# The last stage in two passes over pairs of token tiles, each 1024x1024 projection as seven block products

**Profile.** One profiled execution on the slowest core, in us unless ns is written; L12 is line 12 of the kernel. 1 busy time (PEld: TensorE's weight loads), 2 busy tenths in 40 slices (PEclk: granted clock), 3 DMA queues, 4 the chain that ended last, 5 costly groups with the idle time before them and its releaser, 6 DMA issues. The chain is left out here.

```text
span 2567.7 us, 37923 instructions
## 1 busy us (share of the span) xinstructions
PE 2472.8 (96%) x13620; PEld 2158.5 (84%) x13620; DVE 1701.1 (66%) x3215; ACT 1196.3 (47%) x2438; POOL 380.1 (15%) x226
## 2 busy tenths in 40 slices
PE   6999999999999999999999999979999999999997
PEld 4779888888889888899999998867888888888886
DVE  7887788868886888388888886884343434343434
ACT  4343434343434443288888887973232323232322
POOL 0100000000000000000000000132535353535351
PEclk9999999999999999999999998989999999999998
DMA  3655265535653564666665547976444545444440
GB/s 128 210 158 159 101 206 168 160 111 191 183 138 129 188 178 123 200 201 201 209 197 181 171 135 258 323 221 133 120 116 119 116 119 116 118 117 120 115 110 25
DMA packets 352693, 402.52 MB, mean 157 GB/s; under 512 B 83856, under 2 KB 257056, under 8 KB 346784
## 3 DMA queue, kind: packets, MB, share of 16 engines
q1 hardware_dynamic: 348544, 390.34, 51.4%
q0 software_dynamic: 4000, 10.25, 1.2%
HBM read 265.50 MB, written 136.07 MB: 156 GB/s over the span
## 5 line engine op out<-in xcount | busy, mean ns | idle before, releaser
L1655 DVE TENSOR_TENSOR y_lo<-y_raw,y_hi 128x1024 fp32r<-128x1024 f32 x32 | 39.2, 1225 | 390.0 <-ACT y_hi L1152 390.0
L939 POOL DMA_DIRECT2D yb_d<-y_b x32 | 20.4, 637 | 1582.7 <-ACT y_b L1194 1573.5
L1555 DVE CUSTOM_DVE_ANT_0 prob<-psum,bias 128x640 f32<-128x640 f32 (+4 forms) x256 | 199.1, 778 | 74.8 <-issue 74.2
L1123 ACT ACTIVATE prob<-prob,small 128x640 f32<-128x640 f32 (+4 forms) x256 | 203.9, 797 | 62.1 <-DVE small L1555 62.1
L994 ACT ACTIVATE wop_hi<-w_raw 128x512 fp32r<-128x512 f32 x272 | 165.4, 622 | 132.8 <-DVE w_raw L1293 104.4
L1757 PE MATMUL psum<-xs_lo_b,wop_hi 128*128 128x512 f32 x528 | 206.2, 391 | 0.0
L1757 PE MATMUL psum<-wo_hi,y_hi 128*128 128x512 f32 x512 | 203.5, 397 | 2.2 <-DVE wo_lo L1650 1.5
L1571 DVE TENSOR_TENSOR pt_lo<-psum,pt_hi 128x640 fp32r<-128x640 f32 (+4 forms) x256 | 199.2, 778 | 4.1 <-ACT pt_hi L1132 4.1
L1757 PE MATMUL psum<-wo_lo,y_hi 128*128 128x512 f32 x512 | 200.5, 392 | 0.0
L1757 PE MATMUL psum<-wo_hi,y_lo 128*128 128x512 f32 x512 | 200.4, 391 | 0.0
L1757 PE MATMUL psum<-wg_hi,hT_hi 128*128 128x512 f32 x512 | 199.4, 390 | 0.0
(11 more groups left out here) (213 smaller groups left out, 6461.0 us busy)
## 6 DMA issues: line engine op xcount, KB each, us to landing
w_raw<-in_w_blocks SPq DMA_DIRECT2D x152, 256.0 KB, 4.2
qk_d<-stage_out SPq DMA_DIRECT2D x72, 512.0 KB, 4.5
v_d<-stage_out SPq DMA_DIRECT2D x64, 320.0 KB, 2.3
bq_d<-stage_out SPq DMA_DIRECT2D x64, 256.0 KB, 3.9
g_d<-stage_out SPq DMA_DIRECT2D x64, 256.0 KB, 2.3
ya_d<-y_a SPq DMA_DIRECT2D x128, 128.0 KB, 2.5
bq<-bq_d SPq DMA_DIRECT2D x32, 512.0 KB, 5.5
y_two<-ya_d SPq DMA_DIRECT2D x32, 512.0 KB, 4.7
```

Source lines behind the costliest of these rows:

```text
L939: pool.dma_start(yb_d[pair * P:pair * P + 4 * HEAD, t0:t0 + 4 * CHUNK].rearrange("(h d) t -> d h t", d=HEAD), y_b[y_rows(d), d % 2, :, :]) ...
L1123: act.activation(prob[:, r, NBW - n * P:NBW], prob[:, r, NBW - n * P:NBW], ACT.Exp, bias=a_low(r), scale=-1.0, accum_out=a_sum[:, s, t:t + ...
L1555: dve.tensor_tensor_reduce(out=prob[:, r, NBW - n * P:NBW].rearrange("p (a b) -> p a b", a=2), in0=psum[:, 0:2, 0:n * P // 2], in1=bias[:, ...
L1655: dve.tensor_tensor(y_lo[:, :, :], y_raw[:, s, :, :], y_hi[:, :, :].bitcast(f32), ALU.subtract).then_inc(y_split, 1)
```

**Old kernel.**

- three runs, median (lowest to highest): 2571.3 us (2571.18 to 2573.99)
- span of the profiled execution: 2567.7 us
- PE busy: 2472.8 us, 96%
- DVE busy: 1701.1 us, 66%
- ACT busy: 1196.3 us, 47%
- POOL busy: 380.1 us, 15%
- last stage in the trace: from about 1714 us to the end

**Computes.**

```python
ya = ya * jax.nn.silu(ag)
...
yb = yb * jax.nn.silu(bg)
mix = jnp.concatenate([ya, yb], axis=-1) @ w_out[i]              # 1024 x 1024
h = DN_ALPHA * x + mix
h = h + jax.nn.sigmoid(h @ w_ple_gate[i]) * (p[i] @ w_ple_proj[i])   # 1024 x 1024, 256 x 1024
x = layer_norm(h, ln_g[i], ln_b[i])
```

**Patch.** Pairs of 128-token tiles, 256 tokens, become the unit of the last stage, and it runs in two passes. The first pass makes the output projection of all 16 pairs and stores it to a DRAM scratch array; the second loads it, adds the residual, transposes h and does the gate projection, the embedding and the norm. In both passes the product of 256 tokens by 1024x1024 is cut in halves on all three sides and made as seven products of 128 x 512 by 512 x 512 instead of eight, with sums of token blocks before (four on VectorE) and sums of products after (seven on VectorE, and one copy on ScalarE). Of the seven weight blocks four are sums of blocks; GpSimd makes these for both weights while the chunked attention runs, and keeps them in DRAM. The split weights of one projection are in SBUF at a time, those of the gate replace the others block by block at the end of the first pass. The residual sum moves from VectorE to GpSimd, with x scaled by ScalarE first.

```diff
...
+            def load_w_block(m, b):
+
+                w = (w_out, w_gate)[m]
+                kh, ch, t = ((0, 0, None), (0, 0, 0), (0, 0, 1), (0, 0, 2), (0, 0, 3), (1, 0, None), (1, 1, None))[b]
+                src = (w[kh * HALF:kh * HALF + HALF, ch * HALF:ch * HALF + HALF].rearrange("(k p) n -> p k n", p=P)
+                       if t is None else wt_d[m, t])
+                sp.dma_start(w_in_block(b), src).then_inc(cw_loaded[b], 16)
...
+            def store_mix(p, r):
+                sp.dma_start(mix_d[(2 * p + r) * P:(2 * p + r + 1) * P, :], mst[:, r, :]).then_inc(mix_stored[r], 16)
...
+            for p in range(C_PAIRS):
+                last = p == C_PAIRS - 1
+                sp.wait_ge(blk_split, BLOCKS * p + BLOCKS)
+                if p + 3 < C_PAIRS:
+                    load_y(p + 3)
+                    sp.wait_ge(y_ready, p + 2)
+                    load_g(p + 3)
+                    sp.wait_ge(g_scaled, p + 3)
+                    load_r(p + 3)
+                if p + 2 == C_PAIRS:
+                    sp.wait_ge(y_ready, C_PAIRS)
+                if p + 2 >= C_PAIRS:
+                    load_mix(p + 2 - C_PAIRS)
+                    for r in range(2):
+                        load_x(p + 2 - C_PAIRS, r)
+                if p + 2 == C_PAIRS:
+                    load_p(0)
+                if last:
+                    for b in range(4):
+                        sp.wait_ge(block_done, BLOCKS * p + b + 1)
+                        load_w_block(1, b)
+                sp.wait_ge(part_summed, 7 * p + 5)
+                store_mix(p, 1)
+                if last:
+                    for b in range(4, BLOCKS):
+                        sp.wait_ge(block_done, BLOCKS * p + b + 1)
+                        load_w_block(1, b)
+                sp.wait_ge(part_summed, 7 * p + 7)
+                store_mix(p, 0)
...
+            def weight_sums(m, k, c):
+
+                n = 8 * m + 2 * k + c
+                w = (w_out, w_gate)[m]
+                for kh in range(2):
+                    row = kh * HALF + k * P
+                    pool.dma_start(wt_in[:, kh, :, :], w[row:row + P, :].rearrange("p (j h c) -> p j h c", h=2, c=256)[:, :, c, :]
+                                   ).then_inc(wt_loaded, 16)
+                pool.wait_ge(wt_loaded, 32 * n + 32)
+                if n > 0:
+                    pool.wait_ge(wt_stored, 16 * n)
+                w11, w12, w21, w22 = (wt_in[:, i // 2, i % 2, :] for i in range(4))
+                t3, t1, t2, t4 = (wt_out[:, i, :] for i in range(4))
+                pool.tensor_tensor(t3, w22, w12, ALU.subtract).then_inc(wt_summed, 1)
+                pool.tensor_tensor(t1, w12, w11, ALU.subtract).then_inc(wt_summed, 1)
+                pool.wait_ge(wt_summed, 4 * n + 2)
+                pool.tensor_tensor(t2, w22, t1, ALU.subtract).then_inc(wt_summed, 1)
+                pool.wait_ge(wt_summed, 4 * n + 3)
+                pool.tensor_tensor(t4, w21, t2, ALU.subtract).then_inc(wt_summed, 1)
+                pool.wait_ge(wt_summed, 4 * n + 4)
+                pool.dma_start(wt_d[m, :, :, k, c * 256:c * 256 + 256].rearrange("t p n -> p t n"), wt_out[:, :, :]
+                               ).then_inc(wt_stored, 16)
...
+            def y_join(p):
+                ys = yin[:, p % 3, :, :]
+                pool.wait_ge(yin_loaded[p % 3], 48 * (p // 3 + 1))
+                pool.tensor_tensor(ys[:, 4:8, :], ys[:, 0:4, :], ys[:, 4:8, :], ALU.add).then_inc(y_joined, 1)
+
+            def y_gate(p):
+                ys, gs = yin[:, p % 3, 4:12, :], g_c[:, p % 2, :, :]
+                pool.wait_ge(g_loaded[p % 2], 16 * (p // 2 + 1))
+                pool.wait_ge(r_loaded, 32 * p + 32)
+                pool.tensor_tensor(gs, gs, r_c[:, :, :], ALU.mult).then_inc(g_scaled, 1)
+                pool.wait_ge(y_joined, p + 1)
+                pool.wait_ge(g_scaled, p + 1)
+                pool.tensor_tensor(ys, ys, gs, ALU.mult).then_inc(y_ready, 1)
+
+            def join_h(p, r):
+                hs = hb[p % HB_SLOTS][:, r, :]
+                pool.wait_ge(mix_loaded[p % HB_SLOTS], 16 * (p // HB_SLOTS + 1))
+                pool.wait_ge(x_scaled, 2 * p + r + 1)
+                pool.tensor_tensor(hs, hs, xb[:, :], ALU.add).then_inc(h_done, 1)
...
+            def block_hi(q, b):
+
+                raw = {1: 1, 2: 2, 3: 3, 6: 4}.get(b)
+                if raw:
+                    act.wait_ge(blk_raw, 4 * q + raw)
+                    src = s4raw.rearrange("p (k t) -> p k t", t=P) if b == 6 else blk_sum[:, b, :, :]
+                elif q < C_PAIRS:
+                    act.wait_ge(y_ready, q + 1)
+                    src = y_block(q, *{0: (0, 0), 4: (1, 1), 5: (0, 1)}[b])
+                else:
+                    act.wait_ge(hT_done, 4 * (q - C_PAIRS) + {0: 3, 4: 2, 5: 4}[b])
+                    if b > 0:
+                        act.wait_ge(blk_raw, 4 * q + {4: 2, 5: 4}[b])
+                    src = t_block({0: 1, 4: 2, 5: 3}[b])
+                if q > 0:
+                    act.wait_ge(block_done, BLOCKS * (q - 1) + b + 1)
+                act.activation(blk_hi[:, b, :, :], src, ACT.Copy).then_inc(blk_hi_done, 1)
...
+            def token_sum(q, n):
+
+                b = (1, 2, 3, 6)[n]
+                if q > 0 and b < 6:
+                    dve.wait_ge(block_done, BLOCKS * (q - 1) + b + 1)
+                lo1, lo2, lo3 = (blk_sum[:, i, :, :] for i in (1, 2, 3))
+                if q < C_PAIRS:
+                    dve.wait_ge(y_ready, q + 1)
+                    a11, a12, a21, a22 = (y_block(q, i // 2, i % 2) for i in range(4))
+                else:
+                    p = q - C_PAIRS
+                    dve.wait_ge(a21_copied, p + 1)
+                    dve.wait_ge(hT_done, 4 * p + (3, 3, 3, 4)[n])
+                    a21, a11, a22, a12 = s4_blocks, t_block(1), t_block(2), t_block(3)
+                if n == 0:
+                    if q >= C_PAIRS:
+                        dve.wait_ge(blk_hi_done, BLOCKS * q + 1)
+                    dst, x0, x1, how = lo1, a11, a21, ALU.subtract
+                elif n == 1:
+                    dst, x0, x1, how = lo2, a21, a22, ALU.add
+                elif n == 2:
+                    dve.wait_ge(blk_raw, 4 * q + 2)
+                    dst, x0, x1, how = lo3, lo2, a11, ALU.subtract
+                else:
+                    dve.wait_ge(blk_raw, 4 * q + 3)
+                    if q == 0:
+                        dve.wait_ge(bprobsT_done, B_ALL)
+                    else:
+                        dve.wait_ge(blk_hi_done, BLOCKS * q)
+                    dst, x0, x1, how = s4_blocks, a12, lo3, ALU.subtract
+                dve.tensor_tensor(dst, x0, x1, how).then_inc(blk_raw, 1)
...
+            def block_lo(q, b):
+                dve.wait_ge(blk_hi_done, BLOCKS * q + b + 1)
+                if b in (1, 2, 3):
+                    src = blk_sum[:, b, :, :]
+                elif b == 6:
+                    dve.wait_ge(blk_raw, 4 * q + 4)
+                    src = s4_blocks
+                elif q < C_PAIRS:
+                    src = y_block(q, *{0: (0, 0), 4: (1, 1), 5: (0, 1)}[b])
+                else:
+                    src = t_block({0: 1, 4: 2, 5: 3}[b])
+                dve.tensor_tensor(blk_lo[:, b, :, :], src, blk_hi[:, b, :, :].bitcast(f32), ALU.subtract).then_inc(blk_split, 1)
+
+            def part_sum(q, n):
+
+                banks = gate_banks(q)
+                to = mst if q < C_PAIRS else sg
+                c11, c12, c21, c22 = (to[:, i // 2, i % 2 * HALF:i % 2 * HALF + HALF] for i in range(4))
+                p1_p4, p7_p3, p5, p6_p2 = (psum[:, bank, :] for bank in banks)
+                r = {1: 1, 3: 0}.get(n)
+                if r is not None and 0 < q < C_PAIRS:
+                    dve.wait_ge(mix_stored[r], 16 * q)
+                if r is not None and q > C_PAIRS:
+                    dve.wait_ge(h2_done, 2 * (q - C_PAIRS) - r)
+                if n == 0:
+                    dve.wait_ge(part_snapped, q + 1)
+                    dve.wait_ge(block_done, BLOCKS * q + 4)
+                    dst, x0, x1 = u2, s1, p6_p2
+                elif n == 1:
+                    dve.wait_ge(part_summed, 7 * q + 1)
+                    dst, x0, x1 = c21, u2, p7_p3
+                elif n == 2:
+                    dve.wait_ge(part_summed, 7 * q + 2)
+                    dst, x0, x1 = c22, c21, p5
+                elif n == 3:
+                    dst, x0, x1 = c12, u2, p5
+                elif n == 4:
+                    dve.wait_ge(part_summed, 7 * q + 2)
+                    dve.wait_ge(block_done, BLOCKS * q + 5)
+                    dst, x0, x1 = c21, c21, p1_p4
+                elif n == 5:
+                    dve.wait_ge(block_done, BLOCKS * q + 6)
+                    dst, x0, x1 = c11, s1, p6_p2
+                else:
+                    dve.wait_ge(part_summed, 7 * q + 4)
+                    dve.wait_ge(block_done, BLOCKS * q + 7)
+                    dst, x0, x1 = c12, c12, p7_p3
```

(247 more changed lines are left out.)

722 lines of the change are left out of this document (373 added, 349 removed).

**After the run.** New time over old: 1.0472, so slower.

The changed kernel takes 2692.3 us (median; 2685.7 to 2697.9) against 2571.2 us: a ratio of 1.0472, 95% interval 1.0453 to 1.0492. It is 121 us slower; 2520 us was predicted. The profiled execution has a span of 2693.1 us.

What follows compares the result with a forecast made beforehand. TensorE was taken to bound the last stage. 2571 - 88 (fewer matmuls) + 16 (chain stalls) + 8 (transfers) + 15 (weight swap, last pair) = 2522; predicted 2520 us, 2485 to 2565.

Steps and rivals of the forecast that it cites:

- TensorE's saving: Last stage: seven block products instead of eight drop 24 of a pair's 216 matmuls, 5.5 us per pair, 88 us over 16.
- the prediction's 25.0: Last stage before the change: eight tiles leave in 200 us, so a tile costs 25.0 us and a pair 50.0.
- the 16 and 8 us allowed for VectorE's chain and the transfers: 16 us for second-pass TensorE stalls by sums, sigmoid and PSUM banks; 8 us for first-pass transfers at about 245 GB/s.
- hand-overs: Swapping weights between the passes and the longer last pair cost perhaps 15 us; the first transition loses time as before.
- that VectorE's and GpSimd's work lies side by side: Both passes: added work lands mostly beside TensorE's 19 and 27 us per pair; VectorE 11 and 20, GpSimd 12 and 19.
- a transfer rate and TensorE's loss: Last stage's start before: 241 GB/s took a DMA share of 0.85; the first transition loses time as before.
- the chain through sums, sigmoid and banks: Second pass: this chain may stall TensorE by about a microsecond per pair, 16 us in all.
- a slower case that the prediction named: VectorE's queue holds second-pass pairs to 33 us, transfers first-pass pairs to 21: 2611 us; chance of slower 0.08.

**Why the prediction was wrong.**

**The main cause.** GpSimd's elementwise operations, in the first pass the joining and gating of the attention outputs and in the second the norm's scale and shift, hold up VectorE, and VectorE's block operations feed TensorE. In the first pass they do so by running beside VectorE's operations on SBUF, in the second by that and by results that come late. With GpSimd's operations cut to a few columns in both passes (from the second pair on in the first), and every instruction, wait and transfer kept, the changed kernel took 2520.3 us instead of 2692.3; with those of the first pass alone cut, 2634.3 us. So 172 us hang on GpSimd's arithmetic, 58 of them on the first pass and its ends, 114 on the second.

**What was right: TensorE's saving.** Seven block products instead of eight were to save 5.5 us per pair and 88 us in all. With GpSimd short, a pair took 19.04 + 26.25 = 45.3 us. A tile before takes 25.4 to 25.9 us, read between GpSimd's joins at 1803.67 and 2496.94 us (27 tiles, 25.68 each), 51.4 per pair; the prediction's 25.0, from eight stores in a window of 200 us, was a little short. The saving is 6.1 us per pair, 97 us. That this run, at 2520.3 us, lands on the forecast of 2520 is chance: 97 us saved instead of 88 and no stall in place of the 16 and 8 us allowed for VectorE's chain and the transfers make up for hand-overs that cost more than the 15 us allowed (below).

**The step that failed: that VectorE's and GpSimd's work lies side by side.** The prediction summed each engine for itself, VectorE 11 of 19 us and 20 of 27 us per pair, GpSimd 12 and 19, and found that each fits. Each sum was right by itself: with GpSimd short, VectorE was busy 11.4 and 19.7 us per pair. The durations came from a stretch where the two took turns: GpSimd scaled, shifted and gated between 2106.9 and 2117.9 us, and VectorE was idle from 2106.8 to 2120.3. In the changed kernel they meet. An operation of VectorE with both inputs in SBUF that starts beside a GpSimd operation ends half a microsecond behind it: 4.51 and 5.03 us instead of 0.68, beside GpSimd operations of 4.61 and 4.81 us. In the middle of the first pass (1812 to 2056 us, 11 pairs) the operations on two SBUF inputs are 93 us longer than at 0.69 us each, 8.5 us per pair; the 18 operations come to some 20 us per pair instead of 11. With some 2 us of waits for high parts and products VectorE is then full, and the pair comes to 22.1 us instead of 19.04. No engine waits for a result of GpSimd in that stretch, so a late result is not the cause there.

The trace of the kernel before had shown it, at the start of its last stage, a stretch from which the prediction took only a transfer rate and TensorE's loss. VectorE's low parts of w_out and GpSimd in the timeline of the kernel before:

```profile
1700.06 4.90 DVE L1650 TENSOR_TENSOR wo_lo<-strip_a,wo_hi 128x1024 fp32r<-128x1024 f32 x1 [1.99 <-ACT wo_hi L1210]
...
1705.48 2.77 DVE L1650 TENSOR_TENSOR wo_lo<-strip_a,wo_hi 128x1024 fp32r<-128x1024 f32 x1
...
1709.38 1.20 DVE L1650 TENSOR_TENSOR wo_lo<-strip_a,wo_hi 128x1024 fp32r<-128x1024 f32 x1
...
1701.53 2.34 POOL L951 TENSOR_TENSOR g_c<-g_c,r_c 128x1024 f32<-128x1024 f32 x1
1704.00 3.17 POOL L955 TENSOR_TENSOR y_raw<-y_raw,g_c 128x1024 f32<-128x1024 f32 x1
```

One and the same operation takes 4.90 and 2.77 us beside GpSimd and 1.20 us once GpSimd has ended at 1707.2.

The Trainium skill, on the page "SBUF — State Buffer", section "SBUF: two separate sides", states this as a rule: the two engines share one pair of SBUF ports under an exclusive lock, "not a bandwidth split", held for a whole instruction, and on VectorE's side an operation in a two-port performance mode needs it, or one with two SBUF inputs when GpSimd's operation reads SBUF. This case's traces agree: 4.51 us beside a GpSimd operation of 4.61 for two SBUF inputs, 0.68 us for an input from PSUM.

**The second pass: a small stall was foreseen, a large one came.** About 1 us per pair was allowed for the chain through sums, sigmoid and banks; a pair took 34.1 us where 26.25 were possible, 7.85 us too much. With GpSimd's scale and shift alone cut to 32 of 1024 columns, and both of its additions kept in full, a pair took 26.3 us and the kernel 2582.7 us. These four operations (9.6 us per pair) run late, behind a residual addition that waits for ScalarE. GpSimd and VectorE of the changed kernel around one such place:

```profile
2304.09 2.41 POOL L1080 TENSOR_TENSOR hb<-hb,xb 128x1024 f32<-128x1024 f32 x1 [8.87 <-ACT xb L1380]
2306.46 2.40 POOL L1090 TENSOR_TENSOR hb<-hb,lng 128x1024 f32<-128x1024 f32 x1
2308.94 2.41 POOL L1092 TENSOR_TENSOR hb<-hb,lnb 128x1024 f32<-128x1024 f32 x1
2311.30 2.40 POOL L1090 TENSOR_TENSOR hb<-hb,lng 128x1024 f32<-128x1024 f32 x1
2313.78 2.71 POOL L1092 TENSOR_TENSOR hb<-hb,lnb 128x1024 f32<-128x1024 f32 x1
2316.45 4.72 POOL L1085 TENSOR_TENSOR hb<-hb,sg 128x1024 f32<-128x1024 f32 x2
...
2311.38 2.87 DVE L1918 TENSOR_TENSOR blk_lo<-s4raw,blk_hi 128x512 fp32r<-128x512 f32 x1
2318.85 1.29 DVE L1981 BATCH_NORM_STATS2 small<-hb 128x6 f32<-128x512 f32 x2 [4.60 <-POOL hb L1085]
```

VectorE is held for 2.2 us, then waits 4.60 us for the addition of the embedding queued behind the shift; in nine pairs that wait is 44.0 us. A third way leads over the transfers: the output stores wait for the shift, the next embedding load stands behind them, and ScalarE waits 57.7 us for it in nine pairs:

```profile
ACT p_hi L1389 <- DMA p_raw<-in_pT: 57.7, 9, 7.7
```

Clearing one of the two waits, or both, did not give the time back. With that load moved ahead a pair still took 34.2 us; with the addition moved to VectorE 35.7; with both moved, so that VectorE waited for GpSimd nowhere, 32.7; there VectorE's operations are 5.9 us per pair longer than undisturbed, against 6.4 us above 26.25. Putting the scale and shift ahead of the residual addition made it 36.4, as ScalarE's queue then stood behind a late load of x. How much of the 7.85 us in the changed kernel itself is holding and how much waiting can't be split further: each took the other's place when it was removed.

**The clock adds to each stall.** In the second pass the mean granted clock is 0.91; behind TensorE's waits of some 5 us for a sum of products, matmuls start 0.43 us apart (the 1.2 GHz level) in place of 0.227 (2.4 GHz). In the pair around 2300 us TensorE waits 5.07 us, to 2298.43, and the next twelve matmuls take until 2303.68, 5.25 us instead of 2.7: together 7.6 us, about what a pair takes too much. With the scale and shift cut, TensorE did not wait, and the clock was 1.00.

**What was feared for the first pass and did not matter: the transfers.** 8 us were allowed for them, and 32 in a slower case that the prediction named. Without the repeated load of the reciprocals the DMA share fell from 0.81 to 0.52 (1850 to 2050 us) and the pair only from 22.1 to 21.2 us; with GpSimd short, the pairs ran at 19.04 us under a share of 0.95.

**The hand-overs were under-sized.** 15 us were allowed, for the swap of weights and the longer last pair; the start of the stage was taken to lose what it lost before. With GpSimd short in both passes the first two pairs still take 61.8 us instead of 38.1, and the four periods around the swap of weights 115.5 instead of 83.4: 56 us in all, part of which the kernel before lost at its own start of the stage (with 97 us saved, 46 us remain between 2571.2 and 2520.3). What of this is due to loading and splitting the weights was not tried.

**The chance.** The prediction named a slower case with nearly the right size, 33 us per pair in the second pass and 21 in the first, but gave it 0.08. It put the second pass down to VectorE's queue waiting on GpSimd and ScalarE, which is a part of what happened, and the first to the transfers, which is not; its total of 2611 us is still 81 us short.

**What to carry to other kernels.**

Adding up VectorE's and GpSimd's busy times side by side is no forecast: take GpSimd's time as VectorE's too, as a cautious estimate, wherever VectorE's operations read SBUF alone (in the first pass here GpSimd's 12 us per pair put 8.5 us on VectorE), and look for a place in the trace where the two overlap before giving GpSimd work. It costs only what VectorE can't spare: with the scale and shift short, GpSimd's remaining additions still lengthened VectorE's work by 1.7 us per pair, and the pair lost nothing. A VectorE group whose mean is several times that of the same shape from PSUM is a wait booked as work. And before moving one late operation in a queue, list every queue that stands behind it: here three did, and clearing one brought up the next.

**What was not expected of the hardware.**

- A tiny operation is held as long as a large one: a VectorE tensor_scalar of 128x4 took 4.93 us (1695.90 to 1700.83) beside a GpSimd subtraction that ran from 1696.26 to 1700.80. Why it was held though its record begins first stays open.
- Not held beside GpSimd are operations of 512 columns with an input in PSUM (group means of 674 to 691 ns in the second pass) and the norm's statistics on one SBUF input (681 ns).
- GpSimd's weight sums in the chunked attention, some 47 us of arithmetic, cost nothing that shows: VectorE's main operations there read PSUM, the low parts kept their 773 ns (774 before), and TensorE was busy 99.34 us between 1200 and 1300 us in both kernels.
